# Turning x before it is normalised, with its deviation multiplied in at the copy out of PSUM

## What was changed

x is turned as it lands, not yet normalised. The inverse deviation of each token is placed on the diagonal of a tile, and two matmuls with a tile of ones spread it over all partitions as a row (`rb`); it is multiplied in together with the norm's weight when xT is copied out of PSUM, in eight copies by VectorE. The turn of the norm's weight waits for its load alone; the other small rows are turned after q (`vec2`). The GpSimd queue issues the small weights of the compression and the pool after the second half of kv1 has arrived. The list of PSUM jobs has two more members, in another order.

```diff
-    work("vec", "xT0", "xT1", "xT2", "xT3", "qA", "qB", "kcv", "ksw", "vs", "vw", "mT0", "mT1", "mT2", "mT3",
+    work("xT0", "xT1", "xT2", "xT3", "vec", "rb", "vec2", "qA", "qB", "kcv", "ksw", "vs", "vw", "mT0", "mT1", "mT2", "mT3",
          "pool", "qm")
...
             pe.wait_ge(s_ident, 16)
-            pe.wait_ge(s_vec, 16 * 4)
-
-            o = start(pe, "vec")
-            pe.transpose(o[:, 0:18], vrow[:, :], ident[0:18, 0:18])
-            for i in range(2):
-                m = pe.transpose(o[:, 32 + HALF * i:32 + HALF * (i + 1)], prow[:, i], ident[0:HALF, 0:HALF])
-            m.then_inc(full_of("vec"), 1)
...
-            transposes("xT", xn, s_xn, 0)
+            transposes("xT", x_sb, s_x, 16)
+            pe.wait_ge(s_norm, 16)
+            o = start(pe, "vec")
+            pe.transpose(o[:, 0:8], vrow[0:8, :], ident[0:8, 0:8]).then_inc(full_of("vec"), 1)
+            pe.wait_ge(s_ones, 1)
+            pe.wait_ge(s_diag, 1)
+            o = start(pe, "rb")
+            for t in range(NT):
+                m = pe.matmul(o[:, t * P:(t + 1) * P], ones[:, :], diag[:, t, :], start=True, stop=True, skip_group_check=True)
+            m.then_inc(full_of("rb"), 1)
...
                         for k in range(4 * kh, 4 * kh + 4):
-                            if j == n == 0 and k % 2 == 0:
-                                taken(pe, f"xT{k // 2}")
+                            if j == n == 0:
+                                pe.wait_ge(s_xk, k + 1)
...
+            pe.wait_ge(s_vec, 16 * 3)
+            o = start(pe, "vec2")
+            pe.transpose(o[:, 8:18], vrow2[:, :], ident[0:10, 0:10])
...
             for t in range(NT):
                 act.wait_ge(s_x[t], 16)
-                sumsq(x_sb[:, t, :], xn[:, t, :], t, t + 1)
-                deviation(1 + t, 0, (t, t + 1))
+                act.activation(xn[:, t, :], x_sb[:, t, :], ACT.Square, accum_out=stat[:, t:t + 1]).then_inc(s_ss, 1)
+            deviation(1, 0)
             o = computed(act, "vec")
-            act.activation(vcol[:, 0:18], o[:, 0:18], ACT.Copy)
-            take("vec", vcol[:, 32:32 + CMP_BLOCK], o[:, 32:32 + CMP_BLOCK])
-            taken(act, "vec")
-            for j in (1, 3):
-                o = computed(act, f"xT{j}")
-                for k in (2 * j, 2 * j + 1):
-                    m = act.activation(xT[:, k, :], o[:, (k % 2) * T:(k % 2 + 1) * T], ACT.Copy, scale=vcol[:, k:k + 1])
-                m.then_inc(free_of(f"xT{j}"), 1)
+            take("vec", vcol[:, 0:8], o[:, 0:8])
+            o = computed(act, "rb")
+            take("rb", rbs[:, :], o[:, 0:T])
+            o = computed(act, "vec2")
+            act.activation(vcol[:, 8:18], o[:, 8:18], ACT.Copy)
+            take("vec2", vcol[:, 32:32 + CMP_BLOCK], o[:, 32:32 + CMP_BLOCK])
             act.wait_ge(s_mem, 16)
...
+            dve.memset(ones[:, :], 1.0).then_inc(s_ones, 1)
+            dve.wait_ge(s_ident, 16)
+            variance(0, 2, 1)
+            for t in range(NT):
+                m = dve.tensor_scalar(diag[:, t, :], const("ident"), stat[:, t:t + 1], None, ALU.mult)
+            m.then_inc(s_diag, 1)
+            taken(dve, "vec")
...
+            taken(dve, "rb")
+            for k in range(KD):
+                o = computed(dve, f"xT{k // 2}")
+                m = dve.scalar_tensor_tensor(xT[:, k, :], o[:, (k % 2) * T:(k % 2 + 1) * T], vcol[:, k:k + 1], rbs[:, :],
+                                             ALU.mult, ALU.mult).then_inc(s_xk, 1)
+            dve.wait_ge(s_xk, KD)
+            for name in ("xT0", "xT1", "xT2", "xT3"):
+                dve.sem_inc(free_of(name), 1)
...
-            for t in range(NT):
-                variance(0, 1 + t, 1 + t, (t, t + 1))
-                dve.tensor_scalar(xn[:, t, :], x_sb[:, t, :], stat[:, t:t + 1], None, ALU.mult).then_inc(s_xn, 1)
-            taken(dve, "vec")
...
-            for j in (0, 2):
-                scaled(f"xT{j}", xT[:, 2 * j:2 * j + 2, :], 2 * j)
...
             pool.dma_start(cst[:, P:NK], ins["consts"][:, P:NK]).then_inc(s_const, 16)
+            for j in range(4):
+                computed(pool, f"xT{j}")
+            pool.wait_ge(s_ss, 2)
             pool.dma_start(cstage[:, :], ins["consts"][:, NF:NCONST]).then_inc(s_cst2, 16)
+            pool.dma_start(cst1[:, :], ins["consts"][:, NK:NF]).then_inc(s_cst1, 16)
+            pool.dma_start(braw[:, :], ins["b_gate_up"][0].rearrange("e (q n) -> q e n", q=4)).then_inc(s_bias, 16)
+            arrived(pool, "kv1", 1)
             for g in range(GROUPS):
                 rows = slice(HD * g, HD * g + HD)
...
             for i in range(2):
                 pool.dma_start(w2[HD * i:HD * (i + 1), :], ins["cmp_w2"][0, i]).then_inc(s_cmp, 16)
-            for j in range(4):
-                computed(pool, f"xT{j}")
-            pool.dma_start(cst1[:, :], ins["consts"][:, NK:NF]).then_inc(s_cst1, 16)
-            pool.dma_start(braw[:, :], ins["b_gate_up"][0].rearrange("e (q n) -> q e n", q=4)).then_inc(s_bias, 16)
```

More of the change, by code:

```diff
@@ L285, in build @@
         vcol = sb("vcol", [P, 96])
+        ones, diag, rbs = stacked(gfin_at, 4 * D, ("ones", [P, P]), ("diag", [P, NT, P]), ("rbs", [P, T]))
         w2 = sb("w2", [P, HD])
@@ L291, in build @@
         us = sb("us", [P, 3, 16])
-        vrow = sb("vrow", [18, P])
+        vrow = sb("vrow", [8, P])
+        vrow2 = sb("vrow2", [10, P])
         wrt = sb("wrt", [P, KD, NE])
@@ L343, in build @@
         s_dve, s_pool = sem("dve_chain"), sem("pool_chain")
+        s_diag, s_xk, s_ones = sem("deviations_placed"), sem("x_block_ready"), sem("ones_ready")
+        s_norm = sem("in_norm_mix")
         s_ss, s_var, s_sd, s_xn = sem("sumsq"), sem("variance"), sem("deviation"), sem("normed")
@@ L515, in _ @@
             pe.wait_ge(s_ident, 16)
-            pe.wait_ge(s_vec, 16 * 4)
-            o = start(pe, "vec")
-            pe.transpose(o[:, 0:18], vrow[:, :], ident[0:18, 0:18])
-            for i in range(2):
-                m = pe.transpose(o[:, 32 + HALF * i:32 + HALF * (i + 1)], prow[:, i], ident[0:HALF, 0:HALF])
-            m.then_inc(full_of("vec"), 1)
             def transposes(prefix, src, ready, before):
                 for t in range(NT):
-                    pe.wait_ge(ready, before + t + 1)
+                    pe.wait_ge(ready[t], before if isinstance(before, int) else before[t])
                     for j in range(4):
@@ L559, in _ @@
                             m.then_inc(full_of(name), 1)
+            pe.wait_ge(s_vec, 16 * 3)
+            o = start(pe, "vec2")
+            pe.transpose(o[:, 8:18], vrow2[:, :], ident[0:10, 0:10])
+            for i in range(2):
+                m = pe.transpose(o[:, 32 + HALF * i:32 + HALF * (i + 1)], prow[:, i], ident[0:HALF, 0:HALF])
+            m.then_inc(full_of("vec2"), 1)
             project("kcv", [("kv1", cols(0)), ("kv1", cols(P))])
@@ L570, in _ @@
                 m.then_inc(full_of(name), 1)
-            transposes("mT", mem_sb, s_xn, NT)
+            transposes("mT", mem_sb, [s_xn] * NT, [t + 1 for t in range(NT)])
             project("pool", [("pq", cols(0)), ("pq", cols(P))])
@@ L922, in _ @@
             act.dma_start(cst[:, 0:P], ins["consts"][:, 0:P]).then_inc(s_ident, 16)
-            act.dma_start(vrow[0:8, :], ins["norm_mix"][0].rearrange("(k p) -> k p", p=P)).then_inc(s_vec, 16)
-            act.dma_start(vrow[8:16, :], ins["norm_mem"][0].rearrange("(k p) -> k p", p=P)).then_inc(s_vec, 16)
-            act.dma_start(vrow[16:18, :], ins["pool_scale"][0].rearrange("(k p) -> k p", p=P)).then_inc(s_vec, 16)
+            act.dma_start(vrow[:, :], ins["norm_mix"][0].rearrange("(k p) -> k p", p=P)).then_inc(s_norm, 16)
+            act.dma_start(vrow2[0:8, :], ins["norm_mem"][0].rearrange("(k p) -> k p", p=P)).then_inc(s_vec, 16)
+            act.dma_start(vrow2[8:10, :], ins["pool_scale"][0].rearrange("(k p) -> k p", p=P)).then_inc(s_vec, 16)
             act.dma_start(prow[:, :, :], ins["cmp_pos"][0].rearrange("i (l a) d -> l i (a d)", a=2)).then_inc(s_vec, 16)
@@ L959, in _ @@
                 sumsq(mem_sb[:, t, :], bufM[:, t * D:(t + 1) * D], 4 + t, t + 3)
-            deviation(3, 4)
+            deviation(2, 4)
             def take_and_turn(name, dst, j):
@@ L1104, in _ @@
                 sumsq(ps[:, 2 * t:2 * t + 2, :].rearrange("p b n -> p (b n)"), y_out(NT + t), 12 + t, t + 9)
-                deviation(4 + t, 12, (t, t + 1))
+                deviation(3 + t, 12, (t, t + 1))
         @block.vector
@@ L1132, in _ @@
             dve.memset(stat[:, 28:29], EPS).then_inc(s_zero, 1)
-            dve.memset(kc[:, :], 0.0)
-            link(dve.memset(pc[:, :, :, :, :], 0.0))
-            link(dve.memset(hrep[:, :, :, :, :], 0.0))
+            dve.memset(ones[:, :], 1.0).then_inc(s_ones, 1)
+            dve.wait_ge(s_ident, 16)
+            variance(0, 2, 1)
             for t in range(NT):
-                variance(0, 1 + t, 1 + t, (t, t + 1))
```

(19 more changed lines are left out.)

## The computation

```python
def rms_norm(x, g):
    xf = x.astype(jnp.float32)
    y = xf * lax.rsqrt(jnp.mean(xf * xf, axis=-1, keepdims=True) + EPS)
    return (y * g.astype(jnp.float32)).astype(x.dtype)
...
        h = rms_norm(x, norm_mix[l])
        proj = h @ w_in[l]
        q, kv, nsa_gate, pool_in, q_mem, merge_gate = jnp.split(proj, split_points, axis=-1)
...
        x = x + moe_ffn(rms_norm(x, norm_ffn[l]), w_router[l], b_router[l],
                        w_gate_up[l], b_gate_up[l], w_down[l], b_down[l])
```

## Where the time went without the edit

| what | value |
|---|---|
| median of 3 runs | 1197.37 us (1195.7 to 1198.03) |
| the profiled execution | 1196.24 us, its span 1194.2 us |
| TensorE busy | 1126.8 us, 94% of the span |
| VectorE, ScalarE busy | 257.7 us, 178.2 us |
| chain that ended last | PE 61%, DMA 31%, DVE 6% |
| DMA rate in the first seven of 40 slices | 291, 262, 152, 161, 212, 71, 142 GB/s |
| DMA rate from the twelfth slice to the last but one | 430 to 433 GB/s |

### Its profile

One profiled execution on the slowest core, in us unless ns is written; L12 is line 12 of the kernel. 1 busy time (PEld: TensorE's weight loads), 2 busy tenths in 40 slices (PEclk: granted clock), 3 DMA queues, 4 the chain that ended last, 5 costly groups with the idle time before them and its releaser, 6 DMA issues.

```text
span 1194.2 us, 13514 instructions
## 1 busy us (share of the span) xinstructions
PE 1126.8 (94%) x5458; PEld 493.7 (41%) x5458; DVE 257.7 (22%) x532; ACT 178.2 (15%) x389; POOL 35.5 (3%) x64
## 2 busy tenths in 40 slices
PE   7999999989999999999999999999999999999996
PEld 4988788733333333333333333333333333333331
DVE  1425665332111111211111111111111111111112
ACT  2522332021111111111111111111111111111112
POOL 4340000000000000000000000000000000000000
PEclk9999999999999999999999999999999999999999
DMA  9644524766999999999999999999999999999994
GB/s 291 262 152 161 212 71 142 266 243 277 420 430 431 431 430 431 432 431 432 432 432 431 430 431 431 432 430 433 432 430 431 430 431 431 431 431 431 431 431 199
DMA packets 46510, 440.85 MB, mean 369 GB/s; under 512 B 4434, under 2 KB 5764, under 8 KB 21908
## 3 DMA queue, kind: packets, MB, share of 16 engines
q1 hardware_dynamic: 44400, 436.32, 87.4%
q0 software_dynamic: 1712, 3.54, 1.1%
q10 hardware_dynamic: 372, 0.62, 0.2%
HBM read 439.02 MB, written 1.05 MB: 369 GB/s over the span
## 4 chain that ended last, share of the span: by engine, by line
PE 61%; DMA 31%; DVE 6%; ACT 1%; issue 1%; SPq 0%; DVEq 0%; ACTq 0%
PE ps L827 37%; DMA ring<-in_w_gate_up 29%; PE ps L511 9%; PE ps L744 2%; DMA raw<-in_w_in 2%; PE ps L760 2%; DVE a_sb L1374 2%; PE ps L848 2%; DVE g_sb L1366 1%; DVE g_sb L1370 1%; PE ps L879 1%; ACT s_sb L1077 1%; PE ps L841 1%; PE ps L676 1%; PE ps L567 1%
## 5 line engine op out<-in xcount | busy, mean ns | idle before, releaser
L827 PE MATMUL ps<-ring,xe 128*64 128x512 f32 x2048 | 455.6, 597 | 32.9 <-DMA ring<-in_w_gate_up 32.6
L827 PEld LDWEIGHTS ps<-ring,xe 128*64 128x64 f32 x2048 | 144.8, 137 | 325.8 <-issue 248.6
L827 PE MATMUL ps<-ring,aT 128*64 128x512 f32 x1024 | 226.8, 596 | 0.0
L1366 DVE TENSOR_SCALAR g_sb<-ps 128x512 f32<-128x512 f32 x32 | 22.1, 692 | 762.3 <-PE ps L827 762.3
L827 PEld LDWEIGHTS ps<-ring,aT 128*64 128x64 f32 x1024 | 70.8, 137 | 133.8 <-issue 133.1
L511 PE MATMUL ps<-bufB,raw 128*128 128x256 f32 x512 | 113.1, 380 | 1.3 <-DMA raw<-in_w_in 1.3
L511 PEld LDWEIGHTS ps<-bufB,raw 128*128 128x128 f32 x512 | 96.5, 191 | 14.3 <-DMA raw<-in_w_in 1.7
L1077 ACT ACTIVATE s_sb<-g_sb 128x512 f32<-128x512 f32 x32 | 20.1, 629 | 506.9 <-DVE g_sb L1366 506.9
L848 PE MATMUL ps<-y_sb,scat 64*128 64x512 f32 x264 | 74.3, 641 | 0.7 <-ACT y_sb L1087 0.7
L827 PE MATMUL ps<-bufB,onehot 128*64 128x512 f32 x256 | 62.2, 607 | 1.0 <-DVE onehot L1347 1.0
L1087 ACT ACTIVATE y_sb<-ps 128x512 f32<-128x512 f32 x32 | 19.1, 597 | 206.8 <-PE ps L827 206.8
(11 more groups left out here) (230 smaller groups left out, 610.0 us busy)
## 6 DMA issues: line engine op xcount, KB each, us to landing
ring<-in_w_gate_up SPq DMA_DIRECT2D x128, 2048.0 KB, 30.5
ring<-in_w_down SPq DMA_DIRECT2D x64, 2048.0 KB, 35.0
raw<-in_w_in SPq DMA_DIRECT2D x18, 1024.0 KB, 7.2
raw<-in_w_out SPq DMA_DIRECT2D x4, 1024.0 KB, 5.1
raw<-in_w_mem_kv SPq DMA_DIRECT2D x2, 1024.0 KB, 6.7
raw<-in_w_up_nsa SPq DMA_DIRECT2D x4, 512.0 KB, 6.3
raw<-in_w_in SPq DMA_DIRECT2D x2, 560.0 KB, 26.0
x_sb<-in_x SPq DMA_DIRECT2D x2, 512.0 KB, 4.2
```

Of the source, the lines that this page charges most:

```text
L827: m = pe.matmul(ps[SLOTS * h:SLOTS * (h + 1), bank, :], lhs, rhs[:, 512 * h:512 * (h + 1)], start=start, stop=True, skip_group_check=True)
L1366: dve.tensor_scalar(g_sb[:, :], ps[:, GATE_BANK, :], LIMIT, None, ALU.min).then_inc(e_g, 1)
```

## Expected

TensorE alone was taken to set the pace ahead of the experts. q's +1.8, less the 1.30 wait, left about +0.5 to +0.7; the scores' +0.8 made +1.4, say +1.5: 1198.9 us, range 1196.8 to 1201.2.

## Measured

Run time stayed within half a per cent, up by 0.19%.

The changed kernel takes 1198.88 us (median of 22 runs, 1196.86 to 1201.04), the kernel before 1196.39 us (22 runs, 1194.6 to 1199.45). The ratio is 1.0019, with an interval of 1.0012 to 1.0025: slower by about 2.3 us; the two medians differ by 2.49.

What follows compares the result with a forecast made beforehand.

Steps and rivals of the forecast that it cites:

- q starts 1.7 later, through its banks: At the q job: its banks, now xT1's and xT2's, return only after all eight copies; start near 13.2 us, not 11.53.
- 3.4 was estimated from a wider one: VectorE's eight copies of xT: a 512-wide copy took 0.74 us, so 0.42 for 256, 3.4 together.
- q's ramp (its first products, which run slower than the rest) shrinks by 0.4: At q's first products on TensorE: the 0.4 us ramp was to shrink, partly offsetting q's later start.
- The moved turn of the small rows adds 0.5: On TensorE: the small rows' turn, moved by the change, adds 0.5 us, making +1.8 with q's later start and ramp.
- The 1.30 wait for the fourth weight chunk goes: In kcv: small loads queue behind the chunk and TensorE comes later; 1.30 us saved, leaving +0.5 to +0.7 at the ninth matmul.
- The first scores wait 0.8 for the copy of qm: At the first scores: bank 2 now holds qm, so they wait for ScalarE's copy, 64.99 to 65.59, not starting at 64.88: +0.8.
- The experts hand the shift on whole: At the experts: loads run at 431 GB/s and start as TensorE frees their slots, so any earlier shift passes on whole.

## Looking back

### Why the prediction was right in its figure and wrong in a step

The forecast was 1198.9 us, within 0.2%; measured were 1198.88 us against 1196.39. The ratio, 1.0019, is clear of no change and just inside the 0.2%, though its interval (1.0012 to 1.0025) reaches past it. That the figure agrees so closely is luck: the sum missed its largest term, so the forecast shift was 1.5 us where 2.3 to 2.5 were measured, and the first median of the kernel before (1197.37, of 3 runs) was 1.0 above that of 22 runs. The two errors cancel.

The main cause of the outcome is that q, the first projection, can't start on the first blocks of xT. Its PSUM banks are those of two of the turned blocks and come back only after all eight copies, so TensorE stands idle for 4.08 us, starts q at 13.04 instead of 11.53, and then runs its first 5 us at half clock. With q in two unused banks, and all else as in the changed kernel, the time was 1194.43 us, 0.2% below the kernel before (ratio 0.998) instead of 0.19% above it. Its first scores started 4.65 us earlier than the changed kernel's: 2.16 from q's earlier start, 2.49 from q's speed.

Point by point:

- *q starts 1.7 later, through its banks.* Right: 1.51 (13.04 against 11.53). The eight copies took 3.23 us where 3.4 was estimated from a wider one.
- *q's ramp (its first products, which run slower than the rest) shrinks by 0.4.* This is the step that failed. q took 16.52 us instead of 14.58. The forecast counted the idle stretch as a wait and not as something that changes the speed behind it: the granted clock was 0.50 in the stretches from 12 to 18 us. With 32 turns of x that nobody reads put into that stretch the clock stayed at 1.00, q took 14.03 us and the kernel took 1196.75 us, on a level with the kernel before (0.9999). That is 0.55 less than q's 14.58 in the kernel before, where 0.4 was forecast, but the ramp is not a fixed cost that the change removes: with only its loads reordered the kernel before showed q at 14.03 us too. The term of the clock is 16.52 less 14.03, 2.5 us, about as large as the whole measured loss. The Trainium skill ("TensorE: Matmul & The Clock Gate", section "HAM oscillation — how this bites in real kernels") says that waits between bursts of matmuls let the clock fall, so that the next burst starts slow; this trace agrees, with 4.08 us of idle time and the granted clock at 0.50 behind it.
- *The moved turn of the small rows adds 0.5.* It added 0.28.
- *The 1.30 wait for the fourth weight chunk goes.* It went, and the two projections behind q (kcv and ksw) became 1.57 shorter. Of the 0.27 beyond the wait, 0.23 lies in the eight products ahead of it: they took 1.99 us, where 64 products in a row without a wait take 14.08, or 1.76 for eight. Of the two reasons given, the new order of the loads and TensorE's later coming, the second does it alone: with the loads in the old order the changed kernel took 1198.95 us and had no such wait. In the kernel before, the new order alone removed the wait, and the time was 1196.52 us against 1196.58; its interval (0.9987 to 1.0007) leaves open whether anything was gained. In its profiled execution TensorE waited 2.58 us further on instead, for ScalarE's chain of copies from the landing of the memory, and the granted clock fell to 0.50 behind that wait too.
- *The first scores wait 0.8 for the copy of qm.* Right: 0.76 in that stage. Exchanging two banks took it back in the trace; in the time (1199.37 us) the gain is not resolved.
- *The experts hand the shift on whole.* Nearly: the 2.93 at the first scores was still 2.94 just ahead of the expert products (TensorE's matmuls on the selection of experts start at 268.70 against 265.76), so all was handed on up to there. Inside the expert stage it became 1.80 between the two profiled executions, and it is about 2.3 to 2.5 between the medians. In the profiled pair the waits for expert weights ahead of the first products were 0.4 shorter (32.2 against 32.6); the rest of the difference stays open, and the 22 runs of the kernel before lie 4.9 us apart.

So the terms that the forecast named come to +0.45 at the scores (1.51 - 0.53 + 0.28 - 1.57 + 0.76; the second is from q's start to the start of what follows, 14.50 before and 13.97 with the idle stretch filled) where it had +1.4, and the one it lacked is +2.5.

### What to carry to other kernels

When a job is made startable earlier, check what its output buffer waits for, not only its inputs: jobs dealt to banks in turn change partners when two names are added, and here that decided between 0.2% faster and 0.2% slower. Price an idle stretch of TensorE twice, once as time and once through the granted clock of the work behind it. And before counting the removal of a wait as gain, look for the second chain that ends near the same place.

### What the runs showed of the hardware that was not expected

- Half clock cost q 2.5 us behind an idle stretch of 4.08 us. With the stretch cut to 2.33 us by other work the clock still fell in the profiled execution, but later, when TensorE was busy again, and q was 0.8 shorter.
- In the kernel before with only its loads reordered, the clock fell in the same way at another place: behind a wait of 2.58 us ahead of the memory's turns it read 0.50 from 52 to 55 us, and 64 products took 15.60 us instead of 13.98.
- The same 16 turns of x took 3.33 us at the start of the kernel with the half-filled idle stretch and 1.91 us when repeated at 8.88, though the granted clock reads 1.00 in both. By their durations TensorE was slow at the start, which the column doesn't show. The Trainium skill ("TensorE: Matmul & The Clock Gate", section "What's actually happening") says that TensorE's clock is throttled by default and that activity releases it. The durations agree with that, the granted clock of the profile does not, so near the start the durations are the better witness.
